# Gate/up bias written into the accumulator banks ahead of the products, in the expert loop of a hybrid mixer and mixture-of-experts block

## The chip, the cores and the metric

The kernel runs on one core of a Trainium2 chip. The metric is the device time of one execution in microseconds. Before the change it is 2661.0 us, the median of 3 runs (2655.95 to 2662.53).

## The reference

A block of a transformer on 1024 tokens of width 1024: a mixer (gated linear attention and window attention side by side), then a mixture of 32 experts, 4 of which each token takes. Only the second part is touched. Tokens are sorted by expert and cut into blocks of 128 rows, each with one expert `e`; for these inputs there are 52 blocks. For each block:

```
gu = xb @ w_gate_up[e] + b_gate_up[e]          # [128,1024] @ [1024,2048] + [2048]
gate, up = split(gu, 2)
gate = min(gate, 7);  up = clip(up, -7, 7)
act = (up + 1) * gate * sigmoid(1.702 * gate)
y = act @ w_down[e] + b_down[e]                # [128,1024] @ [1024,1024]
```

## The kernel before, in words

Everything is float32. To keep the precision, each float32 operand of an expert product is split into a high part (rounded to the fast matmul type fp32r) and a low part (the operand less the high part). A product is high x high + high x low + low x high.

**Pieces.** The weights of one expert are 24 pieces of 128 x 1024 in the tile `raw` (on W): pieces 0 to 7 are the gate/up weights of half 0 (512 gate columns beside 512 up columns, one piece for each 128 rows), 8 to 15 those of half 1, 16 to 23 the down weights. ScalarE makes the high part of a piece (`high`, line 1313), VectorE the low part (`low`, line 1754), into a ring of six places (`hi`, `lo`: four in Q, two in more_ring). TensorE then does six matmuls of 512 columns per piece (`product`, line 998), a "pair" of products being twelve. The semaphores are `hi_done`, `lo_done` and `ring_used`; `nth(s)` is the place of piece s in the order of processing, since the first four pieces of the next block (NS to NS+3, with NS = 24) go ahead of pieces 20 to 23 of this one.

**Banks.** PSUM has 8 banks of 128 x 512. Half 0 of gate/up accumulates in banks 0 (gate) and 1 (up), half 1 in banks 2 and 3, down in 4 and 5. Banks 6 and 7 take the transposed rows of the next block (`x_T`), bank 6 also the transposed activations of half 0, bank 2 those of half 1 (`act_T`, transposes on line 689).

**From the banks to the activations,** once for each half h: VectorE adds the bias to both banks into the tile GU = (GS, US) (`glu_sum`, line 1776); ScalarE makes Relu (with a scale of -1 and a bias, which is the clamp at 7) and Sigmoid (lines 1334, 1336); VectorE clips US (`glu_clip`, line 1780) and makes two products (`glu_product`, lines 1784, 1787) into AB. TensorE transposes AB, ScalarE takes the high part (`act_high`, line 1340), VectorE the low part (`act_low`, line 1771). The rows of the next block go the same way (lines 1319 and 1758).

**Order.** Each engine's order is written out by hand and is the same in each block: on VectorE the functions of `block`, on ScalarE those of `from_sigmoid`, on TensorE those of `expert`. Each engine's queue is in order, so a wait holds all behind it. The last block runs without the parts for a next one.

**Loads.** SyncE's queue issues the weights of the next expert (`weights`) while the last block of the expert before is worked on, each group when its pieces of `raw` have been turned into low parts: four groups of gate/up (two DMAs of 1024 KB each), down group 0, the two halves of the gate/up bias spread over all partitions (`biases`, BI, 512 KB each), down group 1. ScalarE waits for a group ahead of its first piece (`w_piece`), and for the bias ahead of piece 12 (`bi_in`). A block with the same expert as the one before it loads nothing. GpSimd gathers the rows of a block and stores its results.

Of the kernel before, what the change touches and what calls it, by code (L numbers as in the profile page):

```python
# [7 lines left out]
P = 128  # L8
# [3 lines left out]
KD = D // P  # L12
# [35 lines left out]
def block_kernel(nc, x, c, w_ada, b_ada, g_pre_mix, g_post_mix, w_in, w_gk_fwd, b_gk_fwd, w_gk_bwd, b_gk_bwd,  # L48
# [3 lines left out]
    with ctx:  # L52
# [3 lines left out]
        def sem(name):  # L56
            return ctx.enter_context(nc.semaphore(name))
# [64 lines left out]
        YS = R[:, 2048:3072]  # L122

        BI = R[:, 3072:5120].rearrange("p (h a n) -> p h a n", h=2, a=2)
        GU = R[:, 5120:6144].rearrange("p (a n) -> p a n", a=2)
        GS, US = GU[:, 0, :], GU[:, 1, :]
        SG = R[:, 6144:6656]

        DG = R[:, 8192:10240].rearrange("p (j n) -> p j n", n=P)
# [173 lines left out]
        plan_ready = sem("plan_ready")  # L303
        gates_ready = sem("gates_ready")
        w_piece = [sem(f"w_piece{g}") for g in range(6)]
        bi_in = sem("bi_in")
        x1_st = sem("x1_st")
        hi_done = sem("hi_done")
        lo_done = sem("lo_done")
# [6 lines left out]
        ah_done = sem("ah_done")  # L316
        al_done = sem("al_done")
        gu_g = sem("gu_g")
        gu_m = sem("gu_m")
        gu_c = sem("gu_c")  # L320
        gu_r = sem("gu_r")
        gu_sig = sem("gu_sig")
# [43 lines left out]
        def _(sp):  # L366
# [84 lines left out]
            def weights(e, before):  # L451
                def gate_up(g):
                    h, k0 = g // 2, 4 * (g % 2)
                    for a_ in range(2):
                        c0 = a_ * FF + h * 512
                        sp.dma_start(raw[:, 4 * g:4 * g + 4, a_ * 512:(a_ + 1) * 512],  # L456
                                     w_gate_up[0, bass.ds(e, 1), k0 * P:(k0 + 4) * P, c0:c0 + 512].rearrange("a (k p) n -> p (a k) n", p=P)).then_inc(w_piece[g], 16)

                def biases():
                    for h in range(2):  # L460
                        sp.dma_start(BI[:, h, :, :], b_gate_up[0, bass.ds(e, 1), :].rearrange("o (a h n) -> o h a n", a=2, h=2)[:, h, :, :]
                                     .broadcast_to([P, 2, 512])).then_inc(bi_in, 16)

                def down(g):
                    sp.dma_start(raw[:, 16 + 4 * g:20 + 4 * g, :],
                                 w_down[0, bass.ds(e, 1), g * 512:(g + 1) * 512, :].rearrange("a (k p) n -> p (a k) n", p=P)).then_inc(w_piece[4 + g], 16)

                if before is None:

                    sp.wait_ge(og_Tr, NT)  # L470
                    gate_up(0)
                    store_rows()
                    gate_up(1)
                    sp.wait_ge(y_ps, NT)
                    biases()
                    sp.wait_ge(x1_st, 16 * NT)
                    sp.wait_ge(xg_in, 16)
                    for g in range(2, 4):
                        gate_up(g)
                    for g in range(2):  # L480
                        down(g)
                    return
                for g in range(4):
                    sp.wait_ge(lo_done, before * NS + nth(4 * g + 3))
                    gate_up(g)
                sp.wait_ge(lo_done, before * NS + nth(19))
                down(0)
                sp.wait_ge(gu_m, before * 2 + 1)
                biases()
                sp.wait_ge(lo_done, before * NS + nth(23))  # L490
                down(1)

# [194 lines left out]
        def _(pe):  # L687
# [303 lines left out]
            def product(s, i, skip=0):  # L991

                h, k = divmod(s % NS, KD)
                rows_h, rows_l = (XTh, XTl) if h < 2 else (ATh, ATl)
                pe.wait_ge(lo_done, NS + nth(s) if i is None else i * NS + (NS + nth(s)))
                for step, (rows, piece) in enumerate(((rows_h, hi), (rows_h, lo), (rows_l, hi))):
                    for a in range(2):
                        m = pe.matmul(PS[:, 2 * h + a, :], rows[:, k, :], piece[place(s)][:, a * 512:(a + 1) * 512],  # L998
                                      start=(k == 0 and step == 0), stop=(k == KD - 1 and step == 2))
                m.then_inc(ring_used, 1 + skip)  # L1000

            def act_T(h, bk):
# [8 lines left out]
                m = tr(PS[0:NE, 2 + t // 4, (t % 4) * P:(t % 4 + 1) * P], GM[:, t, :])  # L1011
            m.then_inc(gmt_ps, 1)
            pe.wait_ge(plan_ready, 1)
            last = pe.value_load(CEI[0:1, NE + 1:NE + 2], min_val=NE - 1, max_val=MAXB - 1)
            pe.wait_ge(xl_done, 1)
            for s in range(AHEAD):
                product(s, None, AHEAD if s == AHEAD - 1 else 0)

            def expert(i, more):

                for s in range(AHEAD, 8):
                    product(s, i)
                for s in range(8, 14):
                    product(s, i)
                pe.wait_ge(ab_ready, i * 2 + 2)
                act_T(0, 6)
                for s in range(14, 16):
                    product(s, i)
                pe.wait_ge(al_done, i * 2 + 1)
                if more:  # L1030
                    pe.wait_ge(xg_in, i * 16 + 32)
                    x_T()
                pe.wait_ge(yb_rd, i + 1)
                for s in range(16, 20):
                    product(s, i, 0 if more or s < 19 else AHEAD)
                if more:
                    pe.wait_ge(xl_done, i + 2)
                    pe.wait_ge(gu_m, i * 2 + 2)
                    for s in range(NS, NS + 2):
                        product(s, i)  # L1040
                pe.wait_ge(ab_ready, i * 2 + 3)
                act_T(1, 2)
                if more:
                    for s in range(NS + 2, NS + AHEAD):
                        product(s, i)
                pe.wait_ge(al_done, i * 2 + 2)
                for s in range(20, NS):
                    product(s, i)
# [24 lines left out]
        def _(a):  # L1073
# [229 lines left out]
            def high(s, i, e1, skip=0):  # L1303

                if s % 4 == 0:
                    a.wait_ge(w_piece[s % NS // 4], e1 * (32 if s % NS < 16 else 16))
                if s % NS == 12:
                    a.wait_ge(bi_in, e1 * 32)
                if i is not None:
                    a.wait_ge(ring_used, i * NS + (nth(s) - RING))  # L1310
                elif nth(s) > RING:
                    a.wait_ge(ring_used, nth(s) - RING)
                a.activation(hi[place(s)], raw[:, s % NS, :], ACT.Copy).then_inc(hi_done, 1 + skip)  # L1313

            def x_high(count, i):
                a.wait_ge(tx_ps, count)
# [5 lines left out]
            a.wait_ge(gates_ready, NT)  # L1322
            x_high(1, None)
            a.wait_ge(gmt_ps, 1)
            a.activation(GMT[:, :, :].rearrange("p (b t) s -> p b (t s)", b=2), PS[0:NE, 2:4, :], ACT.Copy)

            for s in range(AHEAD, 10):
                high(s, None, 1)
# [1 line left out]
            def from_sigmoid(i, e1, e_next):  # L1330

                def sigmoid(h):
                    a.wait_ge(gu_m, i * 2 + (h + 2))
                    a.activation(SG, GS, ACT.Relu, bias=cst[:, 0:1], scale=-1.0).then_inc(gu_r, 1)  # L1334
                    a.wait_ge(gu_r, i * 2 + (h + 1))
                    a.activation(SG, SG, ACT.Sigmoid, bias=cst[:, 1:2], scale=-ALPHA).then_inc(gu_sig, 1)  # L1336

# [8 lines left out]
                    high(s, i, e1, 0 if e_next is not None or s < 19 else AHEAD)  # L1346
                act_high(0, 6)
                if e_next is not None:
                    for s in range(NS, NS + 2):
                        high(s, i, e_next)  # L1350
                    x_high(i + 2, i)
# [3 lines left out]
                        high(s, i, e_next)  # L1355
                for s in range(20, 22):
                    high(s, i, e1)
                act_high(1, 2)
                for s in range(22, NS):
                    high(s, i, e1)  # L1360
                if e_next is not None:
                    for s in range(NS + AHEAD, NS + 10):
                        high(s, i, e_next)

# [19 lines left out]
        def _(v):  # L1384
# [359 lines left out]

            last = v.value_load(CEI[0:1, NE + 1:NE + 2], min_val=NE - 1, max_val=MAXB - 1)

            v.nop().then_inc(gu_m, 1)
            v.nop().then_inc(ab_ready, 1)
            v.nop().then_inc(lo_done, NS)

# [16 lines left out]
            def block(i, more):  # L1767
# [3 lines left out]
                    v.tensor_tensor(ATl[:, 4 * h:4 * h + 4, :], PS[:, bk, :].rearrange("p (k s) -> p k s", k=4),  # L1771
                                    ATh[:, 4 * h:4 * h + 4, :].bitcast(F32), ALU.subtract).then_inc(al_done, 1)

                def glu_sum(h):
                    v.wait_ge(ring_used, i * NS + nth(8 * h + 7))
                    v.tensor_tensor(GU, PS[:, 2 * h:2 * h + 2, :], BI[:, h, :, :], ALU.add).then_inc(gu_m, 1)  # L1776

                def glu_clip(h):
                    v.wait_ge(gu_m, i * 2 + (h + 2))
                    v.tensor_scalar(US, US, LIMIT, -LIMIT, ALU.min, ALU.max).then_inc(gu_c, 1)  # L1780

                def glu_product(h):
                    v.wait_ge(gu_sig, i * 2 + (h + 1))
                    v.scalar_tensor_tensor(out=GS, in0=GS, scalar=LIMIT, in1=SG, op0=ALU.min, op1=ALU.mult).then_inc(gu_g, 1)  # L1784
                    v.wait_ge(gu_g, i * 2 + (h + 1))
                    v.wait_ge(gu_c, i * 2 + (h + 1))
                    v.scalar_tensor_tensor(out=AB[:, h, :], in0=US, scalar=1.0, in1=GS, op0=ALU.add, op1=ALU.mult).then_inc(ab_ready, 1)

                for s in range(8, 13):
                    low(s, i)  # L1790
                glu_sum(0)
                low(13, i)
                glu_clip(0)
                glu_product(0)
# [3 lines left out]
                low(19, i, 0 if more else AHEAD)  # L1798
                if more:
                    low(NS, i)  # L1800
                glu_sum(1)
                if more:
                    x_low(i + 2)
                    low(NS + 1, i)
# [5 lines left out]
                    low(NS + 3, i)  # L1810
                low(20, i)
                low(21, i)
                act_low(1, 2)
                for s in range(22, NS):
                    low(s, i)
                if more:
# [58 lines left out]
```

## Time and profile before

| | |
|---|---|
| median of 3 runs | 2661.0 us |
| profiled execution | 2662.05 us, span 2660.4 us |
| expert loop | about 718 to 2586 us of the span |
| TensorE matmul busy | 2480.0 us, 93% |
| VectorE busy | 2295.6 us, 86% |
| ScalarE busy | 1787.9 us, 67% |
| GpSimd busy | 259.1 us, 10% |

Busy time is the time in which at least one instruction of the engine ran. The rows name engines PE (TensorE matmul), PEld (its weight loads), DVE (VectorE), ACT (ScalarE), POOL (GpSimd), SPq (SyncE's queue). "L1754" is line 1754 of the kernel. In a row "out<-in" are the tiles, PS being the banks.

### The profile page before, as it was taken

Reading aid. Unit: us, or ns where it says so; the run is one execution under the profiler, and the core shown is the slowest. Engines: PE = TensorE matmul, PEld = TensorE weight load, DVE = VectorE, ACT = ScalarE, POOL = GpSimd, SP = SyncE. Lnnn points to the kernel's source line nnn. Section 1 sums busy time; section 2 is a strip of 40 time slices with the busy share of each in tenths; the row PEclk is TensorE's granted clock in tenths of the full one; section 3 lists DMA queues with packets and bytes.
Section 4 is the critical chain, followed back from the end, with each engine's and each line's share of the span. In section 5 each row is a group of like instructions: output and inputs, shape, how many; then the busy total and the mean of one; then the engine's idle time right before and its main releaser. Section 6 shows DMA issues by size and latency. Waiting matters only on the chain.

```text
span 2660.4 us, 36865 instructions
## 1 busy us (share of the span) xinstructions
PE 2480.0 (93%) x11502; PEld 1899.0 (71%) x11502; DVE 2295.6 (86%) x2642; ACT 1787.9 (67%) x2214; POOL 259.1 (10%) x427
## 2 busy tenths in 40 slices
PE   2999888899799999999999999999999999999986
PEld 1467755545477788888888888888887888877762
DVE  6634567836699999999999999999999999999976
ACT  2123434622288888888888888888888888888761
POOL 3000030000200000000000000000000000000006
PEclk8999989999799999999999999999999999999998
DMA  7613310031499692915962769100994665999978
GB/s 299 245 63 128 142 65 1 1 150 64 167 395 396 258 346 76 373 47 204 372 256 106 284 244 374 37 32 32 335 397 175 237 237 218 392 396 396 397 279 314
DMA packets 231198, 593.71 MB, mean 223 GB/s; under 512 B 12960, under 2 KB 14284, under 8 KB 227948
## 3 DMA queue, kind: packets, MB, share of 16 engines
q1 hardware_dynamic: 211568, 521.80, 52.2%
q0 software_dynamic: 19584, 71.31, 7.1%
q8 instruction: 28, 0.46, 0.1%
q14 instruction: 18, 0.15, 0.0%
HBM read 536.43 MB, written 56.64 MB: 223 GB/s over the span
## 4 chain that ended last, share of the span: by engine, by line
DVE 29%; issue 20%; PE 16%; ACT 10%; SPq 5%; DMA 3%; POOL 1%; DVEq 0%; ACTq 0%; POOLq 0%
DVE Q L1754 16%; PE PS L998 7%; DVE more_ring L1754 5%; ACT Q L1313 5%; PE PS L962 4%; SPq L456 4%; DMA R<-in_b_gate_up_dram 3%; DVE R L1776 2%; ACT more_ring L1313 2%; DVE Q L1771 2%; PE PS L689 2%; ACT R L1334 1%; POOL W L682 1%; PE PS L887 1%; DVE R L1784 1%
## 5 line engine op out<-in xcount | busy, mean ns | idle before, releaser
L998 PE MATMUL PS<-Q 128*128 128x512 f32 x4992 | 1209.0, 395 | 4.2 <-DVE Q L1758 2.1
L998 PEld LDWEIGHTS PS<-Q 128*128 128x128 f32 x4992 | 930.9, 189 | 196.3 <-DVE Q L1758 2.5
L1754 DVE TENSOR_TENSOR Q<-W,Q 128x1024 fp32r<-128x1024 f32 x832 | 974.7, 1218 | 11.9 <-ACT Q L1313 10.5
L1313 ACT ACTIVATE Q<-W 128x1024 fp32r<-128x1024 f32 x828 | 827.9, 1051 | 56.5 <-PE PS L998 51.7
L998 PE MATMUL PS<-more_ring,Q 128*128 128x512 f32 x2496 | 608.0, 392 | 2.6 <-DVE Q L1771 2.6
L998 PEld LDWEIGHTS PS<-more_ring,Q 128*128 128x128 f32 x2496 | 465.6, 188 | 117.4 <-issue 18.9
L1754 DVE TENSOR_TENSOR more_ring<-W,more_ring 128x1024 fp32r<-128x1024 f32 x416 | 497.8, 1217 | 10.5 <-ACT more_ring L1313 10.4
L1313 ACT ACTIVATE more_ring<-W 128x1024 fp32r<-128x1024 f32 x416 | 427.6, 1053 | 53.4 <-PE PS L998 38.9
L689 PE MATMUL PS<-ident,R 128*128 128x128 f32 x960 | 144.3, 288 | 46.2 <-DVE Q L1771 28.4
L775 PE MATMUL PS<-Q 128*128 128x512 f32 (+1 forms) x768 | 165.3, 378 | 17.4 <-DVE Q L1478 9.7
L689 PEld LDWEIGHTS PS<-ident,R 128*128 128x128 f32 x960 | 117.6, 147 | 87.9 <-issue 60.3
L775 PEld LDWEIGHTS PS<-Q 128*128 128x128 f32 x768 | 138.0, 201 | 46.1 <-issue 15.1
L1334 ACT ACTIVATE R<-R,st 128x512 f32<-128x512 f32 x104 | 75.4, 725 | 129.7 <-DVE R L1776 129.7
L1776 DVE TENSOR_TENSOR R<-PS,R 128x1024 f32<-128x1024 f32 x104 | 126.6, 1217 | 0.0
L1482 DVE TENSOR_TENSOR Q<-W,Q 128x1024 fp32r<-128x1024 f32 x32 | 40.8, 1276 | 97.7 <-ACT Q L1107 97.7
L637 POOL DMA_DIRECT2D expert_rows<-R x52 | 30.7, 590 | 935.9 <-ACT R L1367 935.9
L632 POOL COPY IX<-R 128x1 int32 x51 | 39.9, 782 | 784.8 <-PE PS L689 784.8
L962 PE MATMUL PS<-W,R 128*128 128x512 f32 x256 | 114.0, 596 | 0.7 <-ACT R L1259 0.7
L1340 ACT ACTIVATE Q<-PS 128x512 fp32r<-128x512 f32 x104 | 61.0, 587 | 63.1 <-PE PS L689 63.1
L962 PEld LDWEIGHTS PS<-W,R 128*128 128x128 f32 x256 | 47.2, 190 | 53.1 <-issue 52.2
L1336 ACT ACTIVATE R<-R,st 128x512 f32<-128x512 f32 x104 | 75.5, 726 | 3.4
L1784 DVE SCALAR_TENSOR_TENSOR R<-R 128x512 f32<-128x512 f32 x104 | 71.6, 688 | 5.4 <-ACT R L1336 1.1
(248 smaller groups left out, 1842.7 us busy)
## 6 DMA issues: line engine op xcount, KB each, us to landing
W<-in_w_gate_up_dram SPq DMA_DIRECT2D x256, 1024.0 KB, 13.9
W<-in_w_down_dram SPq DMA_DIRECT2D x64, 2048.0 KB, 13.9
R<-in_b_gate_up_dram SPq DMA_DIRECT2D x64, 512.0 KB, 14.1
expert_rows<-R POOLq DMA_DIRECT2D x52, 512.0 KB, 7.0
W<-in_w_ada_dram SPq DMA_DIRECT2D x24, 1024.0 KB, 7.2
expert_rows<-W SPq DMA_DIRECT2D x4, 4096.0 KB, 29.6
W<-in_w_in_dram SPq DMA_DIRECT2D x4, 2048.0 KB, 8.8
W<-in_x_dram SPq DMA_DIRECT2D x3, 2048.0 KB, 12.8
```

What stands on the lines that cost most here:

```text
L456: sp.dma_start(raw[:, 4 * g:4 * g + 4, a_ * 512:(a_ + 1) * 512], w_gate_up[0, bass.ds(e, 1), k0 * P:(k0 + 4) * P, c0:c0 + 512].rearrange(" ...
L689: return pe.transpose(dst, src, ident[0:n, 0:n])
L775: m = pe.matmul(PS[:, b, 0:n], rows[:, q % 2, k, :], piece[:, k, 0:n], start=(k == 0 and step == 0), stop=(k == KD - 1 and step == 2))
L962: m = pe.matmul(PS[:, 2 * (t % 2) + s, :], OT[:, k, t * P:(t + 1) * P], wout_sb[:, k, s * 512:(s + 1) * 512], start=(k == 0), stop=(k == K ...
L998: m = pe.matmul(PS[:, 2 * h + a, :], rows[:, k, :], piece[place(s)][:, a * 512:(a + 1) * 512], start=(k == 0 and step == 0), stop=(k == KD ...
L1313: a.activation(hi[place(s)], raw[:, s % NS, :], ACT.Copy).then_inc(hi_done, 1 + skip)
L1334: a.activation(SG, GS, ACT.Relu, bias=cst[:, 0:1], scale=-1.0).then_inc(gu_r, 1)
L1336: a.activation(SG, SG, ACT.Sigmoid, bias=cst[:, 1:2], scale=-ALPHA).then_inc(gu_sig, 1)
L1340: a.activation(ATh[:, 4 * h:4 * h + 4, :], PS[:, bk, :].rearrange("p (k s) -> p k s", k=4), ACT.Copy).then_inc(ah_done, 1)
L1754: v.tensor_tensor(lo[place(s)], raw[:, s % NS, :], hi[place(s)].bitcast(F32), ALU.subtract).then_inc(lo_done, 1 + skip)
L1776: v.tensor_tensor(GU, PS[:, 2 * h:2 * h + 2, :], BI[:, h, :, :], ALU.add).then_inc(gu_m, 1)
L1784: v.scalar_tensor_tensor(out=GS, in0=GS, scalar=LIMIT, in1=SG, op0=ALU.min, op1=ALU.mult).then_inc(gu_g, 1)
```

## The change

ScalarE copies the bias of half h into banks 2h and 2h+1 before the first product of that half (`bias_first`), and the products accumulate onto it: none of the gate/up matmuls starts a new accumulation. VectorE's `glu_sum` is gone; Relu, clip and the first product read the banks. The transposed activations of half 1 go to bank 6, as those of half 0. The bias has a semaphore for each half and is loaded right after gate/up group 0 and group 1. Before the loop, matmuls on banks 0 to 3 leave them in the state in which later matmuls add.

```diff
-        bi_in = sem("bi_in")
+        bi_in = [sem(f"bi_in{h}") for h in range(2)]
 ...
                 for g in range(4):
                     sp.wait_ge(lo_done, before * NS + nth(4 * g + 3))
                     gate_up(g)
+                    if g < 2:
+                        sp.wait_ge(gu_b, before * 2 + g)
+                        biases(g)
                 sp.wait_ge(lo_done, before * NS + nth(19))
                 down(0)
-                sp.wait_ge(gu_m, before * 2 + 1)
-                biases()
                 sp.wait_ge(lo_done, before * NS + nth(23))
                 down(1)
 ...  TensorE
-                                      start=(k == 0 and step == 0), stop=(k == KD - 1 and step == 2))
+                                      start=(h == 2 and k == 0 and step == 0), stop=(k == KD - 1 and step == 2), skip_group_check=True)
 ...
+            pe.wait_ge(hi_done, 1)
+            for a in range(2):
+                m = pe.matmul(PS[:, a, :], hi[0][:, 0:P], hi[0][:, 0:512], start=True, stop=True)
+            m.then_inc(gmt_ps, 1)
+            pe.wait_ge(gu_b, 1)
+            for a in range(2, 4):
+                m = pe.matmul(PS[:, a, :], hi[0][:, 0:P], hi[0][:, 0:512], start=True, stop=True)
+            m.then_inc(gmt_ps, 1)
 ...
+                pe.wait_ge(gu_b, i * 2 + 3)
                 for s in range(8, 14):
                     product(s, i)
 ...
-                    pe.wait_ge(gu_m, i * 2 + 2)
+                    pe.wait_ge(gu_b, i * 2 + 4)
                     for s in range(NS, NS + 2):
                         product(s, i)
                 pe.wait_ge(ab_ready, i * 2 + 3)
-                act_T(1, 2)
+                act_T(1, 6)
 ...  ScalarE
-                if s % NS == 12:
-                    a.wait_ge(bi_in, e1 * 32)
 ...
+            def bias_first(h, e1):
+
+                a.wait_ge(bi_in[h], e1 * 16)
+                a.activation(PS[:, 2 * h:2 * h + 2, :], BI[:, h, :, :], ACT.Copy).then_inc(gu_b, 1)
 ...
                 def sigmoid(h):
-                    a.wait_ge(gu_m, i * 2 + (h + 2))
-                    a.activation(SG, GS, ACT.Relu, bias=cst[:, 0:1], scale=-1.0).then_inc(gu_r, 1)
+                    a.wait_ge(ring_used, i * NS + nth(8 * h + 7))
+                    a.activation(SG, PS[:, 2 * h, :], ACT.Relu, bias=cst[:, 0:1], scale=-1.0).then_inc(gu_r, 1)
 ...
                 act_high(0, 6)
                 if e_next is not None:
+                    bias_first(0, e_next)
                     for s in range(NS, NS + 2):
                         high(s, i, e_next)
                     x_high(i + 2, i)
 ...
-                act_high(1, 2)
+                act_high(1, 6)
                 for s in range(22, NS):
                     high(s, i, e1)
                 if e_next is not None:
+                    a.wait_ge(al_done, i * 2 + 2)
+                    bias_first(1, e_next)
                     for s in range(NS + AHEAD, NS + 10):
                         high(s, i, e_next)
 ...  VectorE
-                def glu_sum(h):
+                def glu_clip(h):
                     v.wait_ge(ring_used, i * NS + nth(8 * h + 7))
-                    v.tensor_tensor(GU, PS[:, 2 * h:2 * h + 2, :], BI[:, h, :, :], ALU.add).then_inc(gu_m, 1)
-
-                def glu_clip(h):
-                    v.wait_ge(gu_m, i * 2 + (h + 2))
-                    v.tensor_scalar(US, US, LIMIT, -LIMIT, ALU.min, ALU.max).then_inc(gu_c, 1)
+                    v.tensor_scalar(US, PS[:, 2 * h + 1, :], LIMIT, -LIMIT, ALU.min, ALU.max).then_inc(gu_c, 1)
 ...
-                    v.scalar_tensor_tensor(out=GS, in0=GS, scalar=LIMIT, in1=SG, op0=ALU.min, op1=ALU.mult).then_inc(gu_g, 1)
+                    v.scalar_tensor_tensor(out=GS, in0=PS[:, 2 * h, :], scalar=LIMIT, in1=SG, op0=ALU.min, op1=ALU.mult).then_inc(gu_g, 1)
 ...
                 for s in range(8, 13):
                     low(s, i)
-                glu_sum(0)
                 low(13, i)
                 glu_clip(0)
                 glu_product(0)
 ...
-                glu_sum(1)
```

## Rows read from the trace of the kernel before

**Rows 1.** Busy time of each engine by stretch, with granted clock, DMA share, GB/s.

```profile
862.00:2275.80 1413.80, 1398.22 (x6388) 1137.73 (x6387) 1405.14 (x1398) 1180.68 (x1279) 103.79 (x160) 1.00 0.60 223
...
2290.00:2500.00 210.00, 202.68 (x916) 165.32 (x915) 203.11 (x202) 169.18 (x185) 14.98 (x24) 0.98 1.04 396
```

**Rows 2.** VectorE in order of time in one block: start us, us, operation.

```profile
1876.48 1.22 DVE L1776 TENSOR_TENSOR R<-PS,R 128x1024 f32<-128x1024 f32 x1
1877.62 1.21 DVE L1754 TENSOR_TENSOR more_ring<-W,more_ring 128x1024 fp32r<-128x1024 f32 x1
1878.75 0.42 DVE L1780 TENSOR_SCALAR R<-R 128x512 f32<-128x512 f32 x1
...
1886.26 0.68 DVE L1771 TENSOR_TENSOR Q<-PS,Q 128x512 fp32r<-128x512 f32 x1
```

**Rows 3.** TensorE in order of time in the same block, with idle and releaser.

```profile
1883.75 3.02 PE L998 MATMUL PS<-Q 128*128 128x512 f32 x12
1887.08 1.09 PE L689 MATMUL PS<-ident,R 128*128 128x128 f32 x8 [0.31 <-DVE Q L1771]
1887.92 3.02 PE L998 MATMUL PS<-Q 128*128 128x512 f32 x12
1890.78 2.88 PE L998 MATMUL PS<-more_ring,Q 128*128 128x512 f32 x12
1893.50 2.88 PE L998 MATMUL PS<-Q 128*128 128x512 f32 x12
...
1896.58 3.00 PE L998 MATMUL PS<-Q 128*128 128x512 f32 x12
1899.56 3.03 PE L998 MATMUL PS<-more_ring,Q 128*128 128x512 f32 x12
1902.42 5.60 PE L998 MATMUL PS<-Q 128*128 128x512 f32 x24
```

**Rows 4.** ScalarE's waits, 862 to 2275.8 us: total us, times, longest.

```profile
ACT R L1334 <- DVE R L1776: 96.3, 80, 1.5
...
ACT more_ring L1313 <- DMA R<-in_b_gate_up_dram: 3.6, 2, 2.2
```

**Rows 5.** ScalarE's groups by line, same stretch: busy us, mean ns | idle before.

```profile
L1313 ACT ACTIVATE Q<-W 128x1024 fp32r<-128x1024 f32 x639 | 639.5, 1051 | 36.3 <-PE PS L998 35.0
...
L1334 ACT ACTIVATE R<-R,st 128x512 f32<-128x512 f32 x80 | 58.0, 725 | 96.3 <-DVE R L1776 96.3
...
L1319 ACT ACTIVATE Q<-PS 128x1024 fp32r<-128x1024 f32 x40 | 41.1, 1028 | 15.3 <-PE PS L689 15.3
```

**Rows 6.** VectorE's operations on the banks, by line: ns min/median/max.

```profile
L1452 DVE COPY R<-PS x4: 691/692/692, 36.4 to 144.2; 128x512 f32<-128x512 f32 x4
```

**Rows 7.** DMA issues (KB each, us to landing), then GB/s, 862 to 2275.8.

```profile
W<-in_w_gate_up_dram SPq DMA_DIRECT2D x256, 1024.0 KB, 13.9
W<-in_w_down_dram SPq DMA_DIRECT2D x64, 2048.0 KB, 13.9
R<-in_b_gate_up_dram SPq DMA_DIRECT2D x64, 512.0 KB, 14.1
expert_rows<-R POOLq DMA_DIRECT2D x52, 512.0 KB, 7.0
...
GB/s 305 226 348 286 30 226 352 283 30 30 226 351 396 302 224 221 30 226 350 284 224 352 285 30 30 30 30 30 225 350 396 396 324 30 215 230 215 230 214 350
```

**Rows 8.** ScalarE and SyncE's queue in order of time, same block.

```profile
1884.81 0.57 ACT L1340 ACTIVATE Q<-PS 128x512 fp32r<-128x512 f32 x1
...
1885.42 1.06 ACT L1313 ACTIVATE Q<-W 128x1024 fp32r<-128x1024 f32 x1
...
1903.41 12.76 SPq L456 DMA_DIRECT2D W<-in_w_gate_up_dram  x6
```

**Rows 9.** Two sums and a bias wait in a DMA-paced block, in order of time.

```profile
2447.86 1.22 DVE L1776 TENSOR_TENSOR R<-PS,R 128x1024 f32<-128x1024 f32 x1
...
2482.73 2.01 ACT L1313 ACTIVATE more_ring<-W 128x1024 fp32r<-128x1024 f32 x2 [2.17 <-DMA R<-in_b_gate_up_dram]
...
2484.97 1.22 DVE L1776 TENSOR_TENSOR R<-PS,R 128x1024 f32<-128x1024 f32 x1
```

More of the change, by code:

```diff
@@ L124, in block_kernel @@
         BI = R[:, 3072:5120].rearrange("p (h a n) -> p h a n", h=2, a=2)
-        GU = R[:, 5120:6144].rearrange("p (a n) -> p a n", a=2)
-        GS, US = GU[:, 0, :], GU[:, 1, :]
+        GS, US = R[:, 5120:5632], R[:, 5632:6144]
         SG = R[:, 6144:6656]
@@ L318, in block_kernel @@
         gu_g = sem("gu_g")
-        gu_m = sem("gu_m")
+        gu_b = sem("gu_b")
         gu_c = sem("gu_c")
@@ L457, in gate_up, with biases @@
                                      w_gate_up[0, bass.ds(e, 1), k0 * P:(k0 + 4) * P, c0:c0 + 512].rearrange("a (k p) n -> p (a k) n", p=P)).then_inc(w_piece[g], 16)
[L459 to L462, printed above, removed]
+                def biases(h):
+                    sp.dma_start(BI[:, h, :, :], b_gate_up[0, bass.ds(e, 1), :].rearrange("o (a h n) -> o h a n", a=2, h=2)[:, h, :, :]
+                                 .broadcast_to([P, 2, 512])).then_inc(bi_in[h], 16)
                 def down(g):
@@ L474, in weights @@
                     sp.wait_ge(y_ps, NT)
-                    biases()
+                    for h in range(2):
+                        biases(h)
                     sp.wait_ge(x1_st, 16 * NT)
@@ L485, in weights @@
                     gate_up(g)
+                    if g < 2:
+                        sp.wait_ge(gu_b, before * 2 + g)
+                        biases(g)
                 sp.wait_ge(lo_done, before * NS + nth(19))
                 down(0)
-                sp.wait_ge(gu_m, before * 2 + 1)
-                biases()
                 sp.wait_ge(lo_done, before * NS + nth(23))
@@ L1013, in _ @@
             pe.wait_ge(plan_ready, 1)
+            pe.wait_ge(hi_done, 1)
[6 more added lines that the diff above has]
+            m.then_inc(gmt_ps, 1)
             last = pe.value_load(CEI[0:1, NE + 1:NE + 2], min_val=NE - 1, max_val=MAXB - 1)
             pe.wait_ge(xl_done, 1)
+            pe.wait_ge(gu_b, 2)
             for s in range(AHEAD):
@@ L1324, in _ @@
             a.wait_ge(gmt_ps, 1)
-            a.activation(GMT[:, :, :].rearrange("p (b t) s -> p b (t s)", b=2), PS[0:NE, 2:4, :], ACT.Copy)
+            a.activation(GMT[:, :, :].rearrange("p (b t) s -> p b (t s)", b=2), PS[0:NE, 2:4, :], ACT.Copy).then_inc(gu_b, 1)
+            a.wait_ge(gmt_ps, 2)
+            bias_first(0, 1)
+            a.wait_ge(gmt_ps, 3)
+            bias_first(1, 1)
             for s in range(AHEAD, 10):
@@ L1745, in _ @@
             last = v.value_load(CEI[0:1, NE + 1:NE + 2], min_val=NE - 1, max_val=MAXB - 1)
-            v.nop().then_inc(gu_m, 1)
             v.nop().then_inc(ab_ready, 1)
@@ L1812, in block @@
                 low(21, i)
-                act_low(1, 2)
+                act_low(1, 6)
                 for s in range(22, NS):
```

## The prediction

> **What bounds the kernel now.** I read the table of busy time by stretch first, then the order of time on VectorE and on TensorE inside one block of the expert loop, then the waits, then the DMA issues. The expert loop runs 52 blocks. Of these, 40 lie in a stretch of 1413.8 us [rows 1], 35.35 us each (the copy of line 1319, one per block, runs 40 times there [rows 5]). In it VectorE is busy 1405.14 us, 35.13 per block, TensorE 1398.22, 34.96 per block, ScalarE 1180.68, 29.5 per block, and the DMA share is 0.60 [rows 1]. The granted clock is 1.00 of full speed, the level of 2.4 GHz, so there is no clock to win in these blocks. Two engines are full; which one is the bound decides what the change is worth.
>
> VectorE has almost no gap. Its instructions follow each other at 1.14 us for a 128x1024 operation: the sum of line 1776 starts at 1876.48 and the next one at 1877.62 [rows 2]. TensorE has few gaps, but they can be found by start times. Two products are 12 matmuls; with nothing to wait for they take 2.86 us after a group of transposes (1887.92 to 1890.78) and 2.72 behind another pair (1890.78 to 1893.50) [rows 3]. But the pair at 1883.75 is followed only at 1887.08, 3.33 us later, and that row names VectorE's line 1771 (the low part of the transposed activations) as releaser: a gap of 0.47. The pair at 1896.58 is followed after 2.98, a gap of 0.12, and the pair after it takes 2.86 where a plain one takes 2.72, 0.14 for starting again. Together 0.73 us per block in which TensorE waits for VectorE. So VectorE sets the pace, and TensorE stands right behind it: with VectorE out of the way, a block can't be shorter than 35.35 - 0.73 = 34.62 us. That is the first result: whatever the change frees on VectorE, TensorE gives back 0.73 per block at most.
>
> **The change, part by part.**
>
> Removed on VectorE: two sums of line 1776 per block. Each holds the queue for 1.14 us by start times [rows 2], 2.28 per block. Added there: the clip (line 1780) and the first product (line 1784) read the bank instead of the SBUF tile. The product has one more operand anyway and stays at 0.69 (line 1771 takes a 128x512 tile from PSUM and one from SBUF in 0.68, a copy of that size out of PSUM takes 0.69 [rows 2, 6]). The clip of 0.42 us [rows 2] is not shown with a PSUM source of this size: it is at least 0.42 and at most the 0.69 of line 1452's copy, which is the nearest row, an operation with one tensor read from PSUM [rows 6]. I take 0.69: 0.27 more, twice, 0.54 per block. VectorE then needs 35.13 - 2.28 + 0.54 = 33.4 us of a block, 33.9 if each of the two products lost 0.27 as well, 32.9 if the clip stayed at 0.42.
> The row shows 0.42 us for 512 fp32 elements with one tensor source in SBUF, and 0.69 for a copy out of PSUM. The Trainium skill, VectorE: DVE Perf Modes, section "Why PSUM operands drop a tier", says that the doubled fp32 rate takes both SBUF read ports, and that an operand in PSUM brings it down to one element a cycle. It speaks against this part of the change. By it the clip costs 0.69 and VectorE 33.4; by the duration before it would be 32.9. Both are under TensorE's 34.62, so the rule takes margin and not time.
>
> Removed on the path into ScalarE: the Relu of line 1334 waited for the sum 80 times in 40 blocks, 96.3 us, 2.4 per block [rows 4]. It now waits only for TensorE's eighth product, and the Relu and Sigmoid come 1.1 to 1.3 us earlier in each half. The Relu reads the bank: between 0.57 (line 1340, a 128x512 copy from PSUM [rows 8]) and 0.725 (itself, from SBUF [rows 5]); I count no change.
>
> Added on ScalarE: two copies of 128x1024 from SBUF into PSUM per block. A write into PSUM is not in the trace; the same size takes 1.028 from PSUM to SBUF and 1.051 from SBUF to SBUF [rows 5]. I take 1.03, 2.06 per block, as both rows lie together; below them 0.9 is open, and above 2.1 (half the rate), as nothing shows what a write to a bank costs. ScalarE then needs 29.5 + 2.06 = 31.6 of 34.6 us. Where they lie: the first stands behind the copy of line 1340 at 1884.81 [rows 8], before the first two pieces of the next block, which move from 1885.42 to about 1886.2. TensorE uses them after four more products, at about 1893, and the next copy (line 1319) then starts when it did, since the two pieces waited for ring places anyway. The second stands behind a new wait for the low part of line 1771. Behind it in the queue are the pieces from NS+4 on, which VectorE and then TensorE take. They start at about 1900.1 instead of 1899.3; TensorE needs that piece at about 1905, so nothing is late. Both are hidden; without the cover each would be 1.03 us a block.
>
> What is late next: with the sum gone VectorE reaches the low part of the first half (line 1771, now at 1886.26 behind a piece's subtraction [rows 2]) about when ScalarE has delivered the high part, and ends it near 1886.2; TensorE is ready at 1883.75 + 2.86 = 1886.61, and between the end of line 1771 (1886.94) and TensorE's start (1887.08) 0.14 passes [rows 2, 3], so the gap of 0.47 goes. In the second half the same operation stands behind the pieces 20 and 21; counted forward from the second product it ends at about 1898.95, and TensorE is then ready at 1898.9. There some 0.13 stays. I take 0.6 us per block won of the 0.73. The bounds are 0.73 and 0.2 (only what is left if the chain of VectorE, which I count to 34.3 us with its own waits, is late at each step).
>
> The DMA side. An expert with one block moves 8 x 1024 + 2 x 2048 + 2 x 512 KB, and beside it 512 KB stored and 512 gathered, 14 MiB or 14.68 MB [rows 7]. At the 396 GB/s of a saturated stretch [rows 1] that is 37.1 us, more than a block. So a run of one-block experts falls behind until the loads set the pace: from one sum of the first half to the next there are then 37.11 us (2447.86 to 2484.97, and ScalarE stood 2.17 us before the bias [rows 9]). The change doesn't alter the bytes. What it alters is their order: each bias half comes behind its gate/up pieces, and the first one is now asked for before the first piece, instead of at piece 12. Issue at 1903.41 [rows 8] plus 14 us to landing [rows 7] is 1917.4, and the piece is wanted at 1885.42 + 35.35 = 1920.8: a margin of 3.4. After the change the bias half lands 1.3 us later (half a MiB at 396), and the block is 0.6 shorter: 1.5. Each further one-block expert takes 37.1 - 34.75 = 2.35 from it, where it took 1.75. So runs of two or three such experts, which cost nothing or 1 us so far, cost 1 and 3 us of the new pace. In the stretch of 40 blocks there is one such longer run (the two neighbouring slices of 396 GB/s) and one shorter [rows 7]; I take off 3. The last eight blocks are DMA-paced in both kernels, as are the first four: nothing is won there, since each waits for bytes. The late bias at piece 12, 1.7 to 2.2 us where such a run ends, [rows 4, 9], goes, and I put 2 us for it where the first run ends.
> The prologue gains four matmuls and two copies on TensorE and ScalarE, under 1.1 us beside the wait for the first transposed tile, in the DMA-paced part: nothing, at most 2 us.
>
> The sum: 40 x 0.6 = 24, less 3, plus 2, is 23. The profiled execution took 2662.05 us (span 2660.4), 1.05 over the median of 2661.0: 2639 for the profiled one, 2638 for the median. A run of this kernel can't be told from no change within 0.3%, 8 us.
>
> **The rivals.**
> (a) VectorE stays the bound, since its chain of waits (for the transposed tile, for the sigmoid, for the pieces) is full at 34.3 and not 33.4. For it: it stands at 35.13 of 35.35 now. Against: 1.74 is taken from it. It gives 0.2 to 0.3 us per block, 40 x 0.25 = 10 less 1: 2650 to 2656.
> (b) Slower: ScalarE's copy into the bank costs twice the row, 2.1 us, and the second one holds the queue behind the new wait. It decides from about 2.2 us for the copy and its wait: from 1900.5 on ScalarE has ten pieces and the store copy before the Relu, 11.3 us, and the Relu may come at 1913.1 at the latest. Then the tile's copy (line 1319) comes 1.1 late and TensorE stands about 0.5 us per block, 52 x 0.5 = 26: 2687. Against it: both rows near it are 1.03 to 1.05, and ScalarE has 5.8 us free.
> (c) The loads take the gain: the bias half asked for ahead of the first piece makes more blocks DMA-paced than I count. If every one-block expert outside the last run costs its 2.35, eight of them, as many as the last run has, take 19 of the 24: 2655 to 2662, no change.
> (d) Everything fits: 0.73 per block, nothing lost in runs, 40 x 0.73 + 2 = 31: 2630.
>
> **How the numbers follow.** The forecast 0.55, (d) 0.10, (a) 0.15, (c) 0.10, (b) 0.10. The time is that of the forecast, 2638; its own range is 2632 to 2646. The range that holds 8 in 10 goes from (d) to the slow end of (a): 2629 to 2658. Faster than 2653: forecast, (d), and most of (a): 0.76. Within 8 us: the rest of (a), (c): 0.14. Slower: 0.10.
>
> **What would show it.** In the profile after, in a stretch without saturated DMA: blocks of 34.7 to 34.8 us; VectorE busy 33.4 per block and idle 1.3, TensorE's row of line 689 without VectorE as releaser in the first half; ScalarE 31.6 busy; the clip at 0.69; the bank copy at 1.03. ScalarE's waits for the bias before the first piece in the last eight blocks, and these still 37.1 us each. I am wrong if TensorE's pairs take longer than 2.72 us beside ScalarE's writes to other banks, if blocks stay over 35 us, or if the DMA waits spread into the middle.

## The result, and the profile after

The changed kernel takes 2628.74 us, the median of 4 runs (2626.12 to 2629.02), beside 2660.15 for the kernel before on the same chip (4 runs). The ratio is 0.988, with a 95% interval of 0.9866 to 0.9894: 31.4 us less. Forecast were 23 us less. The profiled execution has a span of 2627.4 us.

The first view is busy time by stretch, for the stretch from 1500 to 2100 us, where the loads don't set the pace in most blocks. Columns: stretch, its length, then PE, PEld, DVE, ACT and POOL busy us with the number of instructions, the granted clock, the DMA share and GB/s. Before the change:

```profile
1500.00:2100.00 600.00, 593.54 (x2710) 482.72 (x2708) 596.53 (x595) 501.19 (x544) 43.91 (x68) 1.00 0.56 210
```

And after it:

```profile
1500.00:2100.00 600.00, 598.18 (x2768) 495.33 (x2767) 583.13 (x572) 536.20 (x590) 38.30 (x69) 1.00 0.57 214
```

The two full engines have changed places. VectorE had 3.5 us without work in 600 and has 16.9 now; TensorE had 6.5 and has 1.8. From the start times of the rows' copy (once in a block) a free block, one that the loads don't pace, took 35.344 us before and takes 34.518 now, 0.83 less. Both stretches still hold a few blocks that wait for loads. Between two rows' copies with 17 free blocks between them (1322.7 to 1923.6 us before, 1309.9 to 1896.5 after) TensorE is busy for 35.02 of 35.34 us before and for all of 34.51 after, VectorE for 35.19 before and 33.70 after: it has 0.8 us to spare per block.

The same block on TensorE, in order of time (start us, us), answers to [rows 3]:

```profile
1892.42 3.00 PE L998 MATMUL PS<-Q 128*128 128x512 f32 x12
...
1895.26 1.03 PE L689 MATMUL PS<-ident,R 128*128 128x128 f32 x8
...
1896.05 2.98 PE L998 MATMUL PS<-Q 128*128 128x512 f32 x12
...
1898.87 2.88 PE L998 MATMUL PS<-more_ring,Q 128*128 128x512 f32 x12
...
1901.59 2.89 PE L998 MATMUL PS<-Q 128*128 128x512 f32 x12
...
1904.67 3.00 PE L998 MATMUL PS<-Q 128*128 128x512 f32 x12
...
1907.51 2.66 PE L998 MATMUL PS<-more_ring,Q 128*128 128x512 f32 x11
```

No row names a releaser any more. The pair of products ahead of the eight transposes is followed after 2.84 us (3.33 before), the pair behind the transposed activations of half 1 (at 1904.67) after 2.84 (2.98 before). A plain pair still takes 2.72 (1898.87 to 1901.59). The transposes and the pair behind them take 1895.26 to 1898.87, 3.61 us, where they took 3.70 before. Over the free blocks from 900 to 2100 us the medians are 3.62 and 3.68: the engine starts again a little more cheaply when it hasn't stood.

VectorE in that block:

```profile
1899.86 0.68 DVE L1795 TENSOR_SCALAR R<-PS 128x512 f32<-128x512 f32 x1
...
1901.60 0.68 DVE L1799 SCALAR_TENSOR_TENSOR R<-PS,R 128x512 f32<-128x512 f32 x1
1902.32 0.69 DVE L1802 SCALAR_TENSOR_TENSOR R<-R 128x512 f32<-128x512 f32 x1
...
1906.33 0.69 DVE L1790 TENSOR_TENSOR Q<-PS,Q 128x512 fp32r<-128x512 f32 x1
```

Line 1795 is the clip, 0.68 us out of the bank where it was 0.42 in SBUF [rows 2]; the product keeps its 0.68. Line 1790 is the low part of half 1's activations. It ends at 1907.02, 0.49 before TensorE asks for it at 1907.51.

On ScalarE the copy into the banks (line 1326), over the whole execution, with minimum, median and maximum in ns, and what ended the idle time before it (us, times):

```profile
L1326 ACT ACTIVATE PS<-R x104: 1003/1020/1032, 719.4 to 2512.9; 128x1024 f32<-128x1024 f32 x104
...
  DMA R<-in_b_gate_up_dram: 32.4, 13
  DVE Q L1790: 9.2, 12
```

1.02 us each, and it waits for a load in 13 of the 104 times. ScalarE's waits by releaser from 1500 to 2100 (total us, times, longest) show what took the place of the 2.4 us per block for the sum [rows 4]:

```profile
ACT Q L1357 <- PE PS L689: 34.5, 17, 2.1
ACT more_ring L1321 <- PE PS L998: 19.3, 70, 0.3
```

Apart from two waits for a load (3.0 us) and single ones under 1 us, ScalarE now waits for TensorE alone.

### The profile page after: what moved, and what is told of

It reads as the page before. It is cut to its first block, busy times and chain, and to the rows that moved or that the text cites. A ratio compares the mean times of both kernels' runs of the same rounds, so it can differ in the third digit from the quotient of the medians.

```text
span 2627.4 us, 36853 instructions
## 1 busy us (share of the span) xinstructions
PE 2456.8 (94%) x11506; PEld 1896.9 (72%) x11506; DVE 2214.8 (84%) x2538; ACT 1863.2 (71%) x2318; POOL 245.2 (9%) x427
## 4 chain that ended last, share of the span: by engine, by line
PE 59%; DMA 9%; DVE 6%; issue 5%; ACT 3%; SPq 2%; POOL 1%; DVEq 0%; ACTq 0%; POOLq 0%
PE PS L998 48%; DMA R<-in_b_gate_up_dram 8%; PE PS L962 4%; PE PS L689 4%; DVE Q L1773 2%; SPq L455 2%; POOL W L682 1%; PE PS L887 1%; ACT Q L1321 1%; PE PS L821 1%; ACT Q L1332 1%; PE PS L941 1%; DVE W L1648 1%; ACT W L1238 0%; ACT W L1259 0%
## 5 line engine op out<-in xcount | busy, mean ns | idle before, releaser
L998 PE MATMUL PS<-more_ring,Q 128*128 128x512 f32 x2496 | 601.6, 390 | 10.3 <-DVE Q L1790 10.3
L1326 ACT ACTIVATE PS<-R 128x1024 f32<-128x1024 f32 x104 | 106.2, 1021 | 41.7 <-DMA R<-in_b_gate_up_dram 32.4
L1777 DVE TENSOR_TENSOR Q<-PS,Q 128x1024 fp32r<-128x1024 f32 x52 | 63.7, 1225 | 32.2 <-ACT Q L1332 32.2
L632 POOL COPY IX<-R 128x1 int32 x51 | 20.1, 395 | 741.2 <-PE PS L689 741.2
L1353 ACT ACTIVATE R<-R,st 128x512 f32<-128x512 f32 x104 | 75.4, 725 | 3.4
```

Of the source, the lines that this page charges most:

```text
L1326: a.activation(PS[:, 2 * h:2 * h + 2, :], BI[:, h, :, :], ACT.Copy).then_inc(gu_b, 1)
L1777: v.tensor_tensor(Q[:, 9216:10240].rearrange("p (a n) -> p a n", a=2), PS[:, 6:8, :], Q[:, 8192:9216].bitcast(F32).rearrange("p (a n) -> p ...
```

## Experiments

Three theories stood. Theory 1: the gain is the VectorE time set free, up to TensorE's own pace. Theory 2: it is the shorter chain from the last product to Relu, which no longer passes VectorE. Theory 3: it is the new order of the loads. The times are medians with the ratio to the kernel before run beside them; the row "changed kernel" is the run e10_after_again, further down; "free block" is the mean interval between the rows' copies over 29 blocks outside the runs that the loads pace at both ends.

| kernel | median us | ratio (95%) | free block us |
|---|---|---|---|
| before | 2659.3 to 2661.5 | 1 | 35.34 |
| changed kernel | 2628.5 | 0.9885 (0.9868 to 0.9901) | 34.52 |
| e1_load_full | 2675.4 | 1.0055 (1.0039 to 1.0072) | 35.70 |
| e2_load_half | 2633.7 | 0.9905 (0.9889 to 0.9922) | 34.65 |
| e3_before_cut | 2628.7 | 0.9890 (0.9873 to 0.9906) | 34.52 |
| e4_relu_behind_clip | 2628.5 | 0.9881 (0.9865 to 0.9898) | 34.52 |
| e5_pe_light | 2594.4 | 0.9754 (0.9737 to 0.9770) | 33.67 |
| e6_after_nobias | 2602.4 | 0.9776 (0.9759 to 0.9792) | 34.52 |
| e7_before_nobias | 2642.7 | 0.9928 (0.9911 to 0.9944) | 35.34 |
| e8_late_copy | 2645.0 | 0.9946 (0.9930 to 0.9963) | 35.08 |
| e9_copy_after_sigmoid | 2624.7 | 0.9864 (0.9847 to 0.9880) | 34.55 |

**Work put back on VectorE.**

```diff
+                def extra_sum(h):
+                    v.wait_ge(ring_used, i * NS + nth(8 * h + 7))
+                    v.tensor_tensor(SQ[:, 0:1024]..., AB[:, :, 0:512], AB[:, :, 0:512], ALU.add)
 ...
+                extra_sum(0)
                 low(13, i)
 ...
+                extra_sum(1)
                 if more:
 ...
```

> The changed kernel with one more 128x1024 VectorE operation per half (a sum of SBUF tiles into a scratch tile that nobody reads) where the bias sum stood; Relu doesn't wait for it. Theory 1 (the gain is VectorE's freed time, up to TensorE's pace): VectorE needs 33.6 + 2 x 1.14 = 35.9 us per block, blocks of 35.9, about 2680 us, slower than the kernel before. Theory 2 (the gain is the shorter chain from the last product to Relu): the chain is as short as after the change, so 2629 to 2635 us. Theory 3 (the gain is in the loads' order): 2629 us.

> The same with an operation of half the size, about 0.6 us per half. Theory 1: VectorE needs 33.6 + 1.2 = 34.8 us per block, 0.3 over TensorE's 34.5; about 2640 us. Theory 2 and 3: 2629 us.

Measured: 2675.4 and 2633.7 us, free blocks of 35.70 and 34.65. With the full operation the kernel is slower than before the change: VectorE again has as many operations as before, and each of the two clips is 0.26 us dearer. The chain to Relu is as short as in the changed kernel. Theories 2 and 3 fall as the main cause. The half operation is the finer test: it adds two slots of 0.60 us by start times and costs 0.13 per block. Of 1.2 us of added work nearly all went into idle time. The stretch from 1500 to 2100 with the full one:

```profile
1500.00:2100.00 600.00, 588.23 (x2690) 478.16 (x2689) 598.48 (x590) 523.41 (x572) 63.28 (x67) 1.00 0.56 208
```

VectorE has 1.5 us free of 600, TensorE 11.8: the roles of before.

**Work taken from VectorE in the kernel before, the sum kept.** Pieces 14 and 20 get their low part on 64 of 1024 columns only.

```diff
+                n = 64 if i is not None and s in (14, 20) else 1024
-                v.tensor_tensor(lo[place(s)], raw[:, s % NS, :], ...
+                v.tensor_tensor(lo[place(s)][:, 0:n], raw[:, s % NS, 0:n], ...
```

> The kernel before with its sum and Relu's wait for it, but with the low parts of pieces 14 and 20 computed on 64 of 1024 columns only (that part of the computation is left out): 2.1 us less on VectorE per block, nothing changed in the chain or the loads. Theory 1: blocks of 34.5 to 34.6 us, 2628 to 2634 us. Theory 2: blocks stay at 35.35, 2655 to 2661. Theory 3: the same as theory 2.

Measured: 2628.7 us, 34.52 per free block: the change's gain to a tenth of a microsecond per block, with the old chain, the old clip, the old order of loads and no copies into banks. Relu still waits for the sum (from 1500 to 2100 us, total, times, longest):

```profile
ACT R L1334 <- DVE R L1777: 36.5, 35, 1.5
```

This is the run that carries theory 1 from the other side.

**The chain made longer again.**

```diff
                 def sigmoid(h):
-                    a.wait_ge(ring_used, i * NS + nth(8 * h + 7))
+                    a.wait_ge(gu_c, i * 2 + (h + 1))
 ...
+                glu_clip(0)
                 low(13, i)
-                glu_clip(0)
 ...
+                glu_clip(1)
                 if more:
                     x_low(i + 2)
                     low(NS + 1, i)
-                glu_clip(1)
 ...
```

> The changed kernel with the clip ahead of the piece (and of the rows' low part) on VectorE, and Relu waiting for the clip as it waited for the sum before: the same work on each engine, but ScalarE again waits for VectorE once per half. Theory 1: 2629 us, at most 3 more. Theory 2: a good part of the gain goes, 2640 to 2655.

Measured: 2628.5 us and 34.52. Relu waits for the clip again (same stretch):

```profile
ACT R L1351 <- DVE R L1795: 17.1, 34, 0.7
```

That is 0.5 us each, under half of the 1.2 that it waited for the sum [rows 4]; the run before this one kept the wait for the sum, 1.0 us each. In both, Relu's wait for VectorE costs nothing while VectorE has time.

**TensorE made lighter, to see VectorE's own limit.** The down products leave out the step low rows x high piece.

```diff
-                for step, (rows, piece) in enumerate(((rows_h, hi), (rows_h, lo), (rows_l, hi))):
+                steps = ((rows_h, hi), (rows_h, lo), (rows_l, hi)) if h < 2 else ((rows_h, hi), (rows_h, lo))
+                for step, (rows, piece) in enumerate(steps):
 ...
```

> The changed kernel with the third step (low rows x high piece) left out for the eight down pieces: 16 matmuls of 0.227 us, 3.6 us less on TensorE per block. The pace of a free block then shows VectorE's own limit. The prediction's step (VectorE's chain with its waits is 34.3 us): free blocks 34.2 to 34.4, about 2620 us. If instead VectorE is limited by its busy time (33.6): free blocks of about 33.6, and with more blocks paced by the loads (37.1) about 2605 us.

Measured: 2594.4 us; 28 of the 29 blocks counted take 33.53 to 33.57, and the mean of 33.67 comes from one that waits for its loads. This is the disputed step of the prediction, measured by itself: VectorE's limit is its busy time and not the 34.3 us that I had counted along its chain. The stretch, and TensorE's waits in it:

```profile
1500.00:2100.00 600.00, 559.78 (x2549) 449.41 (x2549) 592.49 (x585) 539.23 (x602) 45.59 (x72) 1.00 0.57 212
```

```profile
PE PS L689 <- DVE Q L1791: 19.8, 18, 1.1
...
PE PS L999 <- DVE Q L1791: 12.1, 18, 0.7
...
PE PS L689 <- DVE R L1803: 5.0, 18, 1.0
```

VectorE is busy for 592.49 of 600 (33.41 of 33.56 per block in the 17 free blocks from 1300.9 to 1871.4) and TensorE waits for it at three places in each block.

**The bytes of the bias.** Every expert uses the bias of the first one, and no other is loaded.

```diff
-                    if g < 2:
-                        sp.wait_ge(gu_b, before * 2 + g)
-                        biases(g)
 ...
-                a.wait_ge(bi_in[h], e1 * 16)
+                a.wait_ge(bi_in[h], 16)
```

The second run is the kernel before with its bias loads left out in the same way.

> The changed kernel without bias loads after the first expert's (all experts use its bias). A one-block expert then moves 13.6 MB, 34.4 us at 396 GB/s. If the first and last blocks are paced by bytes: all blocks at 34.5, some ten blocks 2.6 us shorter each, about 2600 us. If they are paced by the wait for the bias itself and its place in the queue alone, the blocks get shorter by 1.3 at most: about 2615 us.

> The kernel before, likewise without bias loads after the first expert's. Paced by bytes: all blocks at 35.35, some nine blocks 1.7 us shorter each, about 2645 us; the distance to the changed kernel without them is then 51 x 0.83 = 42 us rather than 31.

Measured: 2602.4 and 2642.7 us. The intervals of the last ten blocks are 34.49 to 34.55 in the one and 35.33 to 35.35 in the other, and no longer 37.1. So the ends of the loop are paced by bytes: 1 MiB less of 14 takes one-block experts from 37.1 to under a block. The wait for the bias and its place in the queue could have given 1.3 us (half a MiB at 396 GB/s), and 2.6 came; and the third and fourth interval of the first run, 34.39 and 34.42 us at 396 GB/s, are the 13 MiB left. The distance between the two is 40.3 us (42 were expected), against 31.4 with the bias loaded: 9 us of what the change wins on the engines are taken by the loads.

**The place of the first copy on ScalarE.**

```diff
-                    bias_first(0, e_next)
                     for s in range(NS, NS + 2):
                         high(s, i, e_next)
+                    bias_first(0, e_next)
                     x_high(i + 2, i)
```

> The changed kernel with the first bias copy behind the next block's first two pieces on ScalarE, ahead of the rows' copy. If the bias asked for ahead of the first piece costs about 2 us where a run of one-block experts begins to be paced by the loads: 2625 to 2628 us. If it costs nothing: 2629 us.

Measured: 2645.0 us, 16 more than the changed kernel, 35.08 per free block. Both expectations were wrong. The order of time on the two engines in one block of it:

```profile
1904.11 1.06 ACT L1321 ACTIVATE Q<-W 128x1024 fp32r<-128x1024 f32 x1 [0.28 <-PE PS L998]
...
1905.50 1.06 ACT L1321 ACTIVATE Q<-W 128x1024 fp32r<-128x1024 f32 x1 [0.32 <-PE PS L998]
...
1906.46 1.01 ACT L1326 ACTIVATE PS<-R 128x1024 f32<-128x1024 f32 x1
...
1907.41 1.01 ACT L1332 ACTIVATE Q<-PS 128x1024 fp32r<-128x1024 f32 x1
...
1908.45 1.22 DVE L1777 TENSOR_TENSOR Q<-PS,Q 128x1024 fp32r<-128x1024 f32 x1 [1.53 <-ACT Q L1332]
...
1918.01 3.03 PE L998 MATMUL PS<-more_ring,Q 128*128 128x512 f32 x12 [0.26 <-DVE Q L1790]
```

And in the changed kernel:

```profile
1893.70 1.02 ACT L1326 ACTIVATE PS<-R 128x1024 f32<-128x1024 f32 x1
...
1894.65 1.99 ACT L1321 ACTIVATE Q<-W 128x1024 fp32r<-128x1024 f32 x2
...
1896.55 1.01 ACT L1332 ACTIVATE Q<-PS 128x1024 fp32r<-128x1024 f32 x1
...
1897.59 1.23 DVE L1777 TENSOR_TENSOR Q<-PS,Q 128x1024 fp32r<-128x1024 f32 x1 [0.63 <-ACT Q L1332]
```

In the changed kernel the copy lies where ScalarE would have waited for places in the ring; the two pieces behind it then start without a wait. One place later, the pieces wait for the ring (0.28 and 0.32), the copy comes after them, and the rows' copy starts 2.11 us after the first transpose (1905.30 in this trace) where it had been 1.29 (1895.26). VectorE stands 1.53 in front of the rows' low part instead of 0.63. The same wait comes in all 37 blocks from 900 to 2200 us, 56.6 us in total. Over 17 free blocks (1311.1 to 1907.4) VectorE is busy for 33.48 us of 35.08 and idle for 1.60, nearly all of it here. It had 0.8 us to spare per block, and this wait takes more.

**The copy moved to a place with cover.**

```diff
-                    bias_first(0, e_next)
                     for s in range(NS, NS + 2):
                         high(s, i, e_next)
                     x_high(i + 2, i)
                 sigmoid(1)
                 if e_next is not None:
+                    bias_first(0, e_next)
                     for s in range(NS + 2, NS + AHEAD):
```

> The changed kernel with the first bias copy behind the Sigmoid of the second half on ScalarE, ahead of piece NS+2. The copy put one place too late (behind the two pieces, ahead of the rows' copy) had cost 0.57 us per free block, as it pushed the rows' copy and with it VectorE by 1.0 us. Here it pushes neither; piece NS+2 comes at most 0.5 later, and VectorE takes it later still. Free blocks stay at 34.5 us. The bias is asked for 4.6 us later in the queue, so a run of one-block experts has 2 us more before the loads pace it, and the last block starts about 2 us sooner behind its loads: 2624 to 2627 us. If place on ScalarE's queue matters wherever the copy is moved: free blocks over 34.8, over 2638 us.

> The changed kernel once more, on the same chip as the run beside it: 2626 to 2630 us, ratio to the kernel before 0.988.

Measured: 2624.7 beside 2628.5 us on the same chip, so 3.8 less; the two intervals of the ratio to before still overlap (0.9847 to 0.9880 and 0.9868 to 0.9901), so this is likely and not certain. Free blocks take 34.55, 0.03 more. In the run of three one-block experts the interval of 37.1 became 35.73, which makes up for that and no more: the middle 40 intervals together are 0.2 us shorter than in e10_after_again. The first four are 1.8 shorter and the last seven 1.8. ScalarE's wait for the loads has moved back to the first piece (from 2270 to 2560 us of each; changed kernel, then this one):

```profile
ACT PS L1326 <- DMA R<-in_b_gate_up_dram: 17.1, 7, 2.8
```

```profile
ACT Q L1321 <- DMA W<-in_w_gate_up_dram: 19.0, 6, 3.3
```

Of the versions that compute everything it has the lowest median.

## Why the prediction was right or wrong

**Which engine sets the pace, right.** VectorE set it before, TensorE right behind it sets it now; runs e1, e3 and e5 show it from three sides.

**The gain per free block, wrong, and this is the step that failed.** I took 0.6 us; 0.83 was measured. Two terms make the difference.
- I let 0.13 us of the gap in half 1 stand, since I had counted the low part of its activations to end 0.05 after TensorE was ready. It ends 0.49 before. My count along VectorE's chain, piece by piece from the second product, was too slow; the same count gave 34.3 us for a block, and e5 measured 33.56. The estimate from busy time in the same text (33.4, measured 33.41 busy in e5 and 33.70 in the changed kernel) was the better one, and I had set it aside.
- I took 34.62 us as the shortest block of TensorE, by adding the gaps that show as late starts. The measured one is 34.52. Of the 0.10 between them 0.06 is the restart: when TensorE doesn't stand ahead of the eight transposes, these and the pair behind them take 3.62 and not 3.68 (medians). The two gaps were 0.01 and 0.02 larger than I read them (3.33 became 2.85 and 2.99 became 2.85, medians), and the last 0.01 stays open. So even rival (d), "everything fits", was too small at 0.73 per block.

Over the 39 blocks of the middle the 0.23 is 9 us, and the forecast missed the measured gain by 8.4. The range ended at 2629.0, the median came out at 2628.74.

**The price of the clip, right.** 0.68 us against the 0.69 taken. The trace agrees with the rule of the Trainium skill, VectorE: DVE Perf Modes, section "Why PSUM operands drop a tier", that an operand in PSUM costs the doubled fp32 rate. It mattered as margin: e1 puts the two sums' worth of work back and is 0.36 us per block slower than the kernel before (35.70 against 35.34), where two clips have become 0.26 us dearer each, 0.52 in all; VectorE stood 0.15 us per block before and 0.07 in e1, which is part of the rest.

**The copies into the banks, right in size and cover.** 1.02 us against 1.03 taken. That the first one is hidden was right, and e8 shows how narrow that is: one place further back the same copy costs 0.56 per block. The prediction priced a lost cover at up to 1.03 a block, and it named the cover: the two pieces waited for ring places anyway. What it didn't say is that this cover is gone just behind these two pieces, and that VectorE's wait for the rows' copy hangs on it. Rival (b), ScalarE as the bound, did not come: ScalarE is busy for 30.9 of 34.52 us (31.6 were counted).

**Relu earlier, no gain by itself: right.** e3 keeps the wait for the sum and has the same gain; e4 makes Relu wait for VectorE again, by 0.5 us each, and loses nothing.

**The loads, right in kind, a little too dear in the middle.** The DMA-paced blocks keep their 37.1 us, by bytes (e6, e7). Runs of one-block experts in the middle cost 1.7 us of the gain and not 3: the run of three lost that, from the intervals of the blocks there (34.84, 37.12, 34.27 in the changed kernel, 35.34, 36.33, 35.35 before for the same part of the run), and the pair (34.66, 34.38) nothing. From the first rows' copy to the last store copy the loop took 1866.3 us before and 1833.1 after, 33.2 less. 39 x 0.826 = 32.2, less 1.7, leaves 2.7 for the ends, which I had put at 2.

That 2.7 is of one execution. The profiled execution of e10_after_again, the same kernel, has 1835.0 for the loop and leaves 0.8. So the 2 us are neither confirmed nor refuted. One statement about the ends was wrong: the last eight blocks and the first four were not paced by the loads in both kernels. Before the change only five of the last seven intervals were longer than a free block (36.72, 37.87, 36.32, 37.11, 37.10), after it all seven are (35.36, then six of 37.1). The last seven so took 2.2 us of the gain, the first five gave 1.2, and the last block, from its rows' copy to the last store copy, gave 3.6 (51.1 became 47.5; 49.1 in e10_after_again). What the late bias of the first run was worth by itself was not separated. The part ahead of the loop ended between 711.6 and 722.5 us in the profiled executions of the twelve kernels, which do nearly the same there; so spans of single executions differ by several microseconds for no reason of the change, and the comparisons above go by the loop or by medians.

## What to carry to other kernels

Here two engines were both nearly full (99.4% and 98.9% from 1500 to 2100 us), and the gain from relieving the first was the sum of the second's gaps. It is read best from start times: compare a group that had to wait with an equal one that hadn't, the work behind the wait included, since an engine starts again more dearly than it runs on. Busy time per block was here the better estimate of an engine's limit than a count along its queue. A new operation on an engine with idle time was free only in a place where that idle time lay: look for the waits just behind the place, and for what the next engine is waiting for behind them.

## What the runs showed of the hardware

A ScalarE copy of 128x1024 fp32 from SBUF into PSUM takes 1.020 us (104 times, 1003 to 1032 ns), beside 1.051 from SBUF to SBUF and 1.028 from PSUM to SBUF [rows 5], while TensorE writes other banks: its plain pair stayed at 2.72 us. TensorE held the granted clock of 1.00 (the level of 2.4 GHz) at 598.18 us busy of 600. Matmuls that start no accumulation added onto the values that ScalarE had put into the bank, at no cost to TensorE that shows: the same plain pair took 2.72 us before.
